# Expert up products in two passes with w1 released in between, and four smaller moves around the expert stage

## The diff under test

The up products are done in two passes over the eight slices of the width: first all of w1 into bank 0, then all of w3 into bank 5, 256 columns each. A new semaphore `w1_done` is set between them; silu and the reload of w1 wait for it, the multiplication and the reload of w3 for `up_done`. w2 is read with two neighbouring rows per partition (8 KB runs in place of two of 4 KB), so hid is stored with its columns regrouped. `keep_clock`, products whose result nobody reads, runs six times in place of five before the counting products, and twice more ahead of the first index sums. The two shifts ahead of the gating exponentials move ahead of the first picked rows, and the rest of `expert_weights` behind the first loop of jobs. The transposes of p use bank 3. At the end ScalarE alternates the splits of the gate with the copies of pu.

```diff
-            def load_w13(n):
-                for m in range(2):
+            def load_w13(n, halves=(0, 1)):
+                for m in halves:
...
-                src = A["expert_w2"][0, expert_of(n)].rearrange("(c p) n -> p c n", p=P)
+                src = A["expert_w2"][0, expert_of(n)].rearrange("(p c) n -> p c n", p=P)
...
                 end = end_of(pair)
+                sp.wait_ge(w1_done, end)
+                for n in units:
+                    load_w13(n, (0,))
                 sp.wait_ge(up_done, end)
                 for n in units:
-                    load_w13(n)
+                    load_w13(n, (1,))
                 sp.wait_ge(down1_done, end)
...
# ScalarE
-                act.wait_ge(up_done, g + 1)
+                act.wait_ge(w1_done, g + 1)
                 act.wait_ge(hid_ready, g + START)
                 nc.scalar.activation(sil[:], bank[0][:, 0:F], ACT.Silu).then_inc(silu_done, 1)
...
-            split_high_ple(MID_HIGH)
-            split_high_ple(MID_HIGH + 1)
-            copy_pu(0)
-            for i in range(MID_HIGH + 2, N_PLE):
-                split_high_ple(i)
-            copy_pu(1)
-            copy_pu(2)
-            copy_pu(3)
+            for c in range(NC):
+                split_high_ple(MID_HIGH + 2 * c)
+                copy_pu(c)
+                split_high_ple(MID_HIGH + 2 * c + 1)
...
# VectorE
-            def expert_weights():
-                red = nc.vector.tensor_reduce
+            def expert_shifts():
                 gl = lg[:, :, 0:NG]
                 tt(t_g[:], gl, ..., ALU.subtract).then_inc(group_shift, 1)
                 tt(col[:, 4, :], col[:, 3, :], col[:, 2, :], ALU.subtract).then_inc(second_shift, 1)
+            def expert_weights():
+                red = nc.vector.tensor_reduce
                 dve.wait_ge(group_exp, 1)
...
                 dve.wait_ge(silu_done, g + 1)
+                dve.wait_ge(up_done, g + 1)
                 dve.wait_ge(hidT_done, g * FC + START)
-                tt(hid[:], sil[:], bank[0][:, F:2 * F], ALU.mult).then_inc(hid_ready, 1)
+                by_chunk = lambda w: w.rearrange("t (p c) -> t c p", c=FC)
+                tt(hid[:].rearrange("t (c p) -> t c p", c=FC), by_chunk(sil[:]), by_chunk(bank[5][:, 0:F]),
+                   ALU.mult).then_inc(hid_ready, 1)
...
                 select(1, pair_of(1))
+                expert_shifts()
                 dve.wait_ge(n2_stored, 16 * NC)
...
                 job_table(FIRST_JOBS, JOBS)
-                expert_weights()
...
                     job(g)
+                expert_weights()
                 low_p(0)
...
# TensorE
             pe.wait_ge(w13_loaded[1], 64)
-            keep_clock(5)
+            keep_clock(6)
...
+            keep_clock(2)
             index_sums(0)
             pick_rows(0)
...
-                for k in range(NK):
-                    for e in range(2):
-                        last = mm(bank[0][rows[e], :], gT[:, k, rows[e]], w13[slots[e]][:, :, k, :],
-                                  start=(k == 0), stop=(k == NK - 1))
-                last.then_inc(up_done, 1)
+                for m in range(2):
+                    for k in range(NK):
+                        for e in range(2):
+                            last = mm(bank[5 * m][rows[e], 0:F], gT[:, k, rows[e]], w13[slots[e]][:, m, k, :],
+                                      start=(k == 0), stop=(k == NK - 1))
+                    last.then_inc((w1_done, up_done)[m], 1)
```

More of the change, by code:

```diff
@@ L246, in hybrid_block_program @@
         w13_loaded, w2_loaded = ([sem(f"{n}_loaded{s}") for s in range(TURN)] for n in ("w13", "w2"))
-        x1_stored, x_back = sem("x1_stored"), sem("x_back")
+        x1_stored, x_back, w1_done = sem("x1_stored"), sem("x_back"), sem("w1_done")
         sel_ready, idx_summed, rows_cleared, rows_loaded, rows_T, gT_ready, up_done, silu_done, hid_ready, hidT_done, hidT_ready = (sem(n) for n in [
@@ L702, in high_p @@
                 act.wait_ge(p_T, k + 1)
-                nc.scalar.activation(pT_hi[:, k, :], bank[5][:], ACT.Copy).then_inc(pT_hi_ready, 1)
+                nc.scalar.activation(pT_hi[:, k, :], bank[3][:], ACT.Copy).then_inc(pT_hi_ready, 1)
             next_pair = act.value_load(job_at_i[0:1, PAIRS - 2:PAIRS - 1], min_val=PAIRS - 2, max_val=MAX_JOBS)
@@ L1136, in low_p @@
                 dve.wait_ge(pT_hi_ready, k + 1)
-                tt(pT_lo[:, k, :], bank[5][:], pT_hi[:, k, :].bitcast(F32), ALU.subtract).then_inc(pT_lo_ready, 1)
+                tt(pT_lo[:, k, :], bank[3][:], pT_hi[:, k, :].bitcast(F32), ALU.subtract).then_inc(pT_lo_ready, 1)
             def experts():
                 select(1, pair_of(1))
+                expert_shifts()
                 dve.wait_ge(n2_stored, 16 * NC)
@@ L1510, in transpose_p @@
                 for c in range(NC):
-                    last = tr(bank[5][:, c * P:(c + 1) * P], p_sb[:, c, k * P:(k + 1) * P], ident[:])
+                    last = tr(bank[3][:, c * P:(c + 1) * P], p_sb[:, c, k * P:(k + 1) * P], ident[:])
                 last.then_inc(p_T, 1)
```

## The program it belongs to

```python
def hierarchical_moe(h, w_rg, b_rg, w_re, b_re, w1, w3, w2):     # 4 groups x 8 experts, D_EXPERT = 256
    ...                                                          # top-1 group, top-2 experts in it, gates
    hid = jax.nn.silu(jnp.einsum('td,edf->tef', t, w1)) * jnp.einsum('td,edf->tef', t, w3)
    hid = hid * combine[:, :, None].astype(hid.dtype)
    out = jnp.einsum('tef,efd->td', hid, w2)
...
    x = x + hierarchical_moe(rmsnorm(x, ffn_norm[l]), ...)
    g = jax.nn.sigmoid(rmsnorm(x, ple_norm[l]) @ ple_gate_w[l])
    x = x + g * (p[l] @ ple_up_w[l])
return rmsnorm(x, final_norm)
```

## Where the time went without the edit

| what | value |
|---|---|
| median of three runs | 695.13 us |
| profiled execution, its own time / its span | 694.78 us / 693.0 us |
| TensorE busy in the span | 658.4 us (95%) |
| granted TensorE clock, mean | 0.983 |
| TensorE busy, DMA share, GB/s in 410 to 450 us | 39.74 of 40, 1.02, 416 |
| the same in 500 to 550 us | 45.05 of 50, 1.02, 417 |
| granted clock in 350 to 370, 370 to 390, 390 to 410 us | 0.83, 0.91, 1.00 |
| chain of waits, up products of the second job | 385.00 us, lasting 6.87 |
| chain of waits, down products of the first / second job | 5.31 us / 3.62 us |
| up products (L1483), whole span | 138.5 us busy, 608 matrix instructions |
| first picks: 32 matrix instructions at 357.44 us / at 363.98 us | 6.33 us / 3.82 us |
| row transposes (L1449), eight of a job | 1.02 us |
| ScalarE, last six high halves of the gate (L697) | 626.30 us, lasting 6.34 |
| ScalarE, first copy of pu (L725) | 625.33 us, lasting 1.09 |

### One profiled run, no edit

The page is one execution under the profiler, slowest core; times in us unless marked ns, Lnnn a source line. Parts: engine busy times, 40 slices in busy tenths (PEclk is TensorE's granted clock), DMA queues, the critical chain, the costliest instruction groups (busy, mean ns, idle before and its releaser), DMA issues.

```text
span 693.0 us, 9605 instructions
## 1 busy us (share of the span) xinstructions
PE 658.4 (95%) x3107; PEld 444.6 (64%) x3107; DVE 347.8 (50%) x647; ACT 295.8 (43%) x413; POOL 84.8 (12%) x140
## 2 busy tenths in 40 slices
PE   5999999999999999999988999999998899997995
PEld 4788778787787878788765444444443344345884
DVE  5543674655746656573676323324233223448744
ACT  7432649485584856752211212212122112137554
POOL 2000010110101101030001122212222022110000
PEclk9999999999999999999989999999999899999999
DMA  9523232333333333848489599999999999986111
GB/s 309 140 74 109 72 105 75 91 91 91 91 91 91 91 91 91 324 109 336 194 334 384 217 416 417 414 416 416 417 417 414 415 394 417 411 320 231 77 56 67
DMA packets 77658, 161.40 MB, mean 233 GB/s; under 512 B 6846, under 2 KB 49478, under 8 KB 69440
## 3 DMA queue, kind: packets, MB, share of 16 engines
q1 hardware_dynamic: 71072, 150.01, 57.5%
q0 software_dynamic: 5984, 8.94, 3.9%
q10 hardware_dynamic: 576, 2.10, 0.7%
HBM read 156.99 MB, written 16.25 MB: 250 GB/s over the span
## 4 chain that ended last, share of the span: by engine, by line
PE 77%; DMA 10%; SPq 8%; DVE 3%; issue 1%; ACT 1%; DVEq 0%; ACTq 0%; POOLq 0%
PE bank L1291 17%; PE bank L1293 17%; PE bank L1292 17%; PE bank L1483 12%; DMA w<-in_expert_w_dram 8%; PE bank L1499 5%; SPq L295 5%; SPq L300 2%; PE bank L1456 1%; PE bank L1341 1%; PE bank L1449 1%; PE bank L1347 1%; DMA y_rows<-y_sb,dst_idx_st 1%; PE bank L1272 1%; PE bank L1440 1%
## 5 line engine op out<-in xcount | busy, mean ns | idle before, releaser
L1483 PE MATMUL bank<-w,gT 128*64 128x512 f32 x608 | 138.5, 608 | 8.1 <-DMA w<-in_expert_w_dram 7.4
L1291 PE MATMUL bank<-hT_hi,w_hi 128*128 128x512 f32 x320 | 126.3, 395 | 0.0
L1293 PE MATMUL bank<-hT_hi,w_lo 128*128 128x512 f32 x320 | 124.7, 390 | 0.0
L1292 PE MATMUL bank<-hT_lo,w_hi 128*128 128x512 f32 x320 | 124.5, 389 | 0.0
L1483 PEld LDWEIGHTS bank<-w,gT 128*64 128x64 f32 x608 | 52.4, 140 | 89.3 <-issue 89.3
L833 DVE TENSOR_TENSOR w_lo<-raw,w_hi 128x1024 fp32r<-128x1024 f32 x56 | 68.4, 1230 | 44.0 <-ACT w_hi L589 28.4
L1291 PEld LDWEIGHTS bank<-hT_hi,w_hi 128*128 128x128 f32 x320 | 60.1, 188 | 18.0 <-issue 5.3
L1499 PE MATMUL bank<-w,hidT 128*64 128x512 f32 x304 | 71.1, 609 | 0.0
L1116 DVE TENSOR_TENSOR hid<-sil,bank 128x256 f32<-128x256 f32 x19 | 8.0, 421 | 122.8 <-ACT sil L681 122.8
L1293 PEld LDWEIGHTS bank<-hT_hi,w_lo 128*128 128x128 f32 x320 | 60.1, 188 | 12.8
L1292 PEld LDWEIGHTS bank<-hT_lo,w_hi 128*128 128x128 f32 x320 | 60.1, 188 | 12.0
(11 more groups left out here) (272 smaller groups left out, 1019.6 us busy)
## 6 DMA issues: line engine op xcount, KB each, us to landing
w<-in_expert_w_dram SPq DMA_DIRECT2D x96, 1024.0 KB, 18.2
raw<-in_w_in_dram SPq DMA_DIRECT2D x48, 512.0 KB, 3.8
raw<-in_w_out_dram SPq DMA_DIRECT2D x8, 512.0 KB, 4.4
gate_raw<-in_ple_gate_w_dram SPq DMA_DIRECT2D x4, 1024.0 KB, 22.6
yg<-y_rows SPq DMA_DIRECT2D x6, 512.0 KB, 7.4
x_res<-in_x_dram SPq DMA_DIRECT2D x4, 512.0 KB, 4.9
n_rows<-n ACTq DMA_DIRECT2D x4, 512.0 KB, 5.6
x_rows<-x_res SPq DMA_DIRECT2D x1, 2048.0 KB, 17.4
```

The source lines that it names most:

```text
L1291: mm(dst, hi_s, hi_m, start=start, stop=False)
L1292: mm(dst, hi_s, lo_m, start=False, stop=False)
L1293: return mm(dst, lo_s, hi_m, start=False, stop=stop)
L1483: last = mm(bank[0][rows[e], :], gT[:, k, rows[e]], w13[slots[e]][:, :, k, :], start=(k == 0), stop=(k == NK - 1))
```

## Timing with the edit

New time over old: 0.9963, so close to no change.

The changed kernel takes 693.02 us in the median against 695.13 before, over 20 executions each. The ratio is 0.9963 with an interval of 0.995 to 0.9977: 2.6 us faster (0.0037 x 695.1; 1.6 to 3.5 by the interval), where 5.1 had been forecast. The ratio and its interval leave out one execution of the changed kernel that took 2354 us.

The account below looks back on a forecast made before the run. Expert-stage transfers (about 15 us a pair, full at some 416 GB/s) were taken to end last, so only their idle time could be won: 695.1 - 7 - 0.5 + 3 = 690.6, stated as 690.0 us, range 684.5 to 694.5.

Parts of the forecast that it names:

- Time is won where the transfers idle: Expert stage: filling the transfers' idle stretch of 385 to 392.5 us before the first refill brings about 7.5 us.
- the table load moved out of the way: First job: with the gating shifts early, the 1.28 us table load no longer precedes the first silu; TensorE idled 1.99 there.
- the kept clock: Head of the expert stage: a clock kept up returns the down products from 5.31 to 3.62 us, some 1.7.
- the picks: First pick: extra products could save 2.5 us, but sel comes at 362.93 us anyway, so about 0.5 is left.
- the halfway release: First refill: releasing w1 halfway through the up products saves half of their 6.87 us, about 3.4.
- the longer runs of w2: Loading of w2 in the expert stage: longer runs save 0.5 us.
- The new order: End: ScalarE's last split and its low half end later; add_experts starts almost 4 us later, the end about 3.
- may be smaller: End: the 3 us cost of ScalarE's new order might be less, so 690.6 was stated as 690.0 us.
- The way to be slower: Up products: if doubled weight loads cost 128 ns each unhidden, 1.3 us more a job, time about 704 us.

## Afterwards

### Why the prediction had the sign right and the size too large

The main cause of the measured outcome is a gain at the head of the expert stage of about 6 us, won by filling a stretch in which the transfers idled (335 in place of 54 GB/s in 385 to 392.5 us), of which the new order of ScalarE's work at the end gives back nearly 4. Both halves were run apart. The whole change with the old order at the end is at 0.9911 of the kernel before, 6.2 us faster (0.0089 x 695.1; 4.2 to 8.1 by the interval). The new order alone, put on the kernel before, is at 1.0055, 3.8 us slower (2.4 to 5.3). Together 2.4 us; the whole change measured 2.6 (ratio 0.9963, 693.02 us; 1.6 to 3.5). The prediction had 7.5 and 3, and 690.0 us. Its total is outside what was measured. Each of its two parts is inside the interval of the run that measured it, so how the shortfall is shared between them is told by the best values alone.

- **Time is won where the transfers idle: right.** The slice of 385 to 392.5 us, ahead of the first reload, went from 54 to 335 GB/s, and in the profiled executions the last job started 7.45 us earlier (600.28 against 607.73), where 7.5 had been summed.
- **What of that reaches the time: by the best values too high.** 7.5 us were carried through to the end; with the old order kept, 6.2 arrived. The terms that fell short are those of the head: the table load moved out of the way (1.99), the kept clock (1.7) and the picks (0.5), together 4.2. Without the extra products and with the shifts behind the table again, on top of the old order, the kernel was at 0.9939 against 0.9911: the head's moves are worth about 1.9 us, though the intervals overlap (0.9916 to 0.9962, 0.9883 to 0.9939). The 4.2 us that remained without them (0.9939) are near the 3.9 counted for the halfway release and the longer runs of w2. The head's moves did what was said of them on the spot: with them the pair's second job started at 380.19 us, without them at 384.31. But of these 4.1 us only 1.8 were left at the last job (602.06 against 603.90). The transfers had little idle time left to fill: they moved 338 against 210 GB/s in the slice of 385 to 392.5 us, which at 418 GB/s is about 2.3 us of transfers (an estimate).
- **The extra products at the picks save 0.5 us: only where the clock held.** The picks are the products that take the first job's rows out of n2. In all seven traces with the extra products the first pick took 3.82 us in place of 6.33, and TensorE then waited some 1.83 us for sel, the selection matrix of the next. In three of them the second pick took 3.82 us as well, and the first job started 0.5 to 0.8 us earlier than before (368.01 to 368.25 us against 368.77). In the other four the second pick ran partly at the low clock (5.44 to 6.76 us); in the profiled execution of the change the first job so started 1.3 us later than before (370.11). The traces do not show this delay at the last job: it started at 600.28 us there, and at 602.06 in the one whose first job started at 368.01.
- **The halfway release saves 3.4 us: not settled.** Waiting for all up products before either reload took the ratio from 0.9911 to 0.9950 with the old order (2.7 us by the best values), but only from 0.9963 to 0.9966 with the new one (0.2 us). In the latter trace the last job did start later (604.81), and yet its result was copied at 617.22, ahead of the 618.66 with the release: there, the early job had waited for ple_up.
- **The longer runs of w2 save 0.5 us: allowed, not shown.** With 4 KB runs the full queue moves 416 GB/s, with 8 KB runs 419, and the ratios are 0.9979 (0.9956 to 1.0002) and 0.9963. The Trainium skill, in "DMA: Bandwidth & Descriptors", section "Where 436 GB/s comes from", puts the ceiling of the fabric at 435 GB/s; the rates here stay below it. The note in that section puts transfers between HBM and SBUF at about 358 GB/s; the measured 416 to 419 lie above that, and the measurement decides.
- **The new order costs about 3 us: right in kind; the clock was left out.** The reason given was that the last low half of the gate ends late and stands ahead of the addition of the experts' rows. From the copy of the last job's result to that addition, four traces with the new order and the splits of ple_up in place took 15.44 to 15.49 us, four with the old order 12.30 to 12.89. On the kernel before that is 3.2 us later (15.49 against 12.33), where almost 4 had been counted. Nearly 1 of these had been taken off again, as the sum of x and the experts' rows waits for a landing at 636.24 us; but that row is the third addition, and the first stood at 634.67, straight behind the last low half, so there was hardly any slack. Two splits ahead of each copy, everything else as changed, took 13.61 us and brought the kernel to 0.9913: it is the end of the last low half that counts, not how the copies are spread. The Trainium skill, in "TensorE: Matmul & The Clock Gate", section "Architectural detail: the array is 16× 32×32, not 1× 128×128", calls the queues of ScalarE and VectorE strictly first in, first out; the trace agrees, the returned rows being added only at 634.12, straight behind the last low half (632.91 + 1.29) and with no wait for their transfer.

The best value of the measured cost is 3.8 us and not 3. In the traces the rest is TensorE's clock, for which the sum had no term at this place. With the new order TensorE sits idle for some 6.06 us before the transposes of x2, the sum of x and the experts' rows, and then works at the low clock. The first and the ninth gate product behind them, in the kernel before and in the kernel before with the new order alone:

```profile
639.16 0.47 PE L1291 MATMUL bank<-gate_hi,h3T_hi 128*128 128x512 f32 x1 [0.67 <-issue]
...
641.08 0.40 PE L1293 MATMUL bank<-gate_hi,h3T_lo 128*128 128x512 f32 x1
```

```profile
643.25 0.77 PE L1287 MATMUL bank<-gate_hi,h3T_hi 128*128 128x512 f32 x1
...
646.15 0.39 PE L1289 MATMUL bank<-gate_hi,h3T_lo 128*128 128x512 f32 x1
```

From the copy of the last job's result (622.34 and 623.47 us) to the first of them it is 16.82 us and 19.78, 3.0 more; from the first to the ninth 1.92 and 2.90, 1.0 more. Together that is 3.9, near the 3.8 of the time. The first gate product takes 0.76 to 0.77 us in the four traces with the new order and 0.47 in the four with the old. With two splits ahead of each copy it takes 0.77 too, but from the copy of the result to the ninth gate product pass 20.39 us, against 20.06 with the old order and 23.13 in the changed kernel.

The windows from 634 to 642 us, before and after (window, length, busy times of PE, PEld, DVE, ACT, POOL, granted clock, transfer share, GB/s):

```profile
634.00:642.00 8.00, 6.65 (x32) 5.15 (x31) 7.14 (x11) 3.80 (x8) 0.00 (x0) 1.00 1.00 383
```

```profile
634.00:642.00 8.00, 5.80 (x17) 4.32 (x18) 6.71 (x11) 2.23 (x4) 0.00 (x0) 0.57 0.49 198
```

The granted clock there is 1.00 before and 0.57 after, and in the chain of waits after, five gate products stand 0.43 us each where those after them take 0.23. The prediction even shaded this term downwards ("may be smaller"), by the best value the wrong way.

- **The way to be slower, doubled weight loads that do not hide: did not happen.** A job's up products take 6.91 us against 6.87 with 64 loads in place of 32, and a whole job 12.15 against 12.42.
- **Not foreseen: the last job's silu stands behind the splits of ple_up**, which wait for a landing (607.12 us); TensorE idled 2.60 us and did the down products in 6.30 us in place of 3.65. It looks like the main loss in the profile and is not: the same wait (2.63 us) stood in the trace of the kernel at 0.9913. With the splits behind the last job the wait was gone, but pu came later, and the kernel was at 0.9977. A wait of 2.06 us at the same place stood in the trace of the kernel before with the new order alone. That it blunts further gains at the head is likely, but no run shows it by itself.

Left open: the exact worth of the release (0.2 or 2.7 us by the best values of two pairs of runs), and how the shortfall of 2.5 us is shared between the head and the end.

### What to carry to other kernels

When two in-order engines feed each other (here high halves, then low halves) ahead of work that waits for a transfer, sum up when the last of them ends in the new order; a slot left free early and a copy put ahead of the last piece come back nearly in full (filling the slot and moving that copy back, about 1 us each, gave 1.85 us of 15.46), and the matrix engine that idles meanwhile adds its clock. A gain at the head of a stage bound by transfers was worth here about the idle transfer time that it filled (1.8 to 1.9 us of 4.1); follow it from there to the last job's start and to the end, event by event, before counting it. And check a wait that catches the eye against a second trace: if the fast kernels have it too, it is not the main cause.

### What the runs showed of the hardware

- Weight loads of 64 columns, 139 ns each in the mean, hide behind products of 256 columns: twice as many cost 0.04 us of 6.9. The Trainium skill, in the section "Architectural detail: the array is 16× 32×32, not 1× 128×128" of "TensorE: Matmul & The Clock Gate", says that TensorE's queue can pull weight loads ahead of products in flight; the trace agrees.
- A wait of TensorE of some 1.83 us, with 1.96 us of filler products and a pick just before it, was followed by the low clock in four traces and by the full clock in three of the same program part: 5.44 to 6.76 us against 3.82 us for the same 32 instructions, with a granted clock of 0.83 to 0.92 against 1.00 in 350 to 370 us. Filler ahead of one wait did not always protect the next.
- Executions of the one changed kernel spread from 689.2 to 697.9 us (apart from the one of 2354 us), wider than the whole effect. The profiled one lay 2.5 us above the median, and that of the kernel with late splits of ple_up 1.7 us below its own, so that their spans (693.8 and 690.9) rank them opposite to their medians (693.02 and 694.37).
